# First use of the weights rebuilt in a two-layer trunk on eight cores: five staging tiles throughout, layer 0 cast twice, w_out outside the ring

## What was changed

- **Staging.** Five tiles in all: the old five up to step 7, then `lng1`, `lnb1`, `mlg`, `mlb`, `mt`.
- **Layer 0's parts** (32, and four xq) are cast at their first use and not written back; in steps 8 to 15 they are loaded as f32 and cast again, and written back then. From step 16 on they are loaded as bf16.
- **w_out** leaves the ring. Layer 0's pieces are cast into `wo` itself (steps 1 to 8) and written back from there by two DMAs at step 12; layer 1's are cast into `mtb` and written back from it, one a step in steps 10 to 21. There is no `load_out` at step 10.
- **Casts** for unit s+1 stand at the end of GpSimd's step s, before `rstd`; the other casts of step s after `halo_in`. `store_parts` becomes `write_back`, called before a staging tile is used again and once a step.
- **Memory.** Sequence 0's second half is loaded in step 0, normalised in step 1 and transposed in step 2; the k and w parts are used in steps 2 to 5. For later sequences the halves are loaded in steps 22 and 25 (54 and 57, 86 and 89), the affine is two steps and the transposes three steps later, the affine before `halo_in`; k and w are used two a step in steps 28 to 31 (60 to 63, 92 to 95). On TensorE they stand at the end of a step, and their copies at the start of ScalarE's next step. ScalarE's scale stands after `unit_decay`, VectorE's shift after `unit_scan`.
- **Start.** The weights of zf are the first load; x of block 0 comes in four DMAs, and the first projection waits for each when it needs it.

The diff, cut to its core:

```diff
         for f in range(len(self.cast_list)):
-            t = f % 5 if f < early else f % 2
+            t = (0, 1, 2, 3, 4)[f % 5] if f < early else (0, 1, 5, 6, 7)[f % 5]
...
+    def is_cast(self, part):
+        if part[0] in ("k", "w"):
+            return part[1] == 0
+        return part[1] < (8 if part[0] else 16)
+    def goes_back(self, part):
+        return self.is_cast(part) and (part[0] != 0 or part[1] >= 8)
...
-    k.stage = [k.lng[1], k.lnb[1]] + k.xres
+    k.stage = [k.lng[1], k.lnb[1]] + k.xres + [k.mlg, k.mlb, k.mt]
...
     def cast(part):
+        f = k.cast_no[part]
+        pool.wait_ge(S[f"stage{k.stage_of[f]}"], 16 * k.stage_turn[f])
+        if part[:2] == ("o", 0):
+            half, g = divmod(part[2], 6)
+            out = k.wo[:, half, 2 * g:2 * g + 2, :].rearrange("p k f -> p (k f)")
+        elif part[:2] == ("o", 1):
+            out = k.mtb[:]
+            pool.wait_ge(*k.full("mt", 0, 1))
+            pool.wait_ge(S["bounce"], 16 * part[2])
...
+        if s >= 8 and k.memory_rows(s, 2):
+            memory_affine(*k.memory_rows(s, 2))
         if k.has_unit(v):
             halo_in(v)
-        if s > 8:
-            for part in k.casts[s]:
-                cast(part)
-        if k.memory_rows(s, 2):
-            memory_affine(*k.memory_rows(s, 2))
+        for part in k.other_casts(s):
+            cast(part)
         if j == 4 and it + 1 < k.nsb:
             load_x(it + 1)
-        if s < 8:
-            for part in k.casts[s + 1]:
-                cast(part)
+        for part in k.unit_casts(s + 1):
+            cast(part)
         if k.out_tile(s):
             rstd(k.out_tile(s))
...
+    def stage(part):
+        f = k.cast_no[part]
+        t = k.stage_of[f]
+        if k.stage_before[f] is not None:
+            write_back(k.stage_before[f])
+            sp.wait_ge(S["recast"], k.stage_before[f] + 1)
+        if t >= 5:
+            sp.wait_ge(S["mtb"], 2)
+        Y.dma_start(out=k.stage[t][:], in_=weights_f32(k, part)).then_inc(S[f"stage{t}"], 16)
...
+        for part in k.other_casts(s):
+            stage(part)
+        if k.other_casts(s - 1) or k.unit_casts(s):
+            write_back(k.cast_no[(k.unit_casts(s) or k.other_casts(s - 1))[-1]] + 1)
         if k.memory_rows(s):
             load_memory(*k.memory_rows(s))
-        for part in parts[4:8]:
+        loads = [part for part in k.other_parts(s) if not k.is_cast(part)]
+        for part in loads[:-1]:
             load_part(part)
         if reload:
             load_out(tile[0], tile[1], 0)
-        for part in parts[8:]:
+        for part in loads[-1:]:
             load_part(part)
...
+        if s == 12:
+            write_back_out()
+        if s == 22:
+            sp.wait_ge(S["recast"], len(k.cast_list))
             load_norm(1)
+            load_affine()
```

More of the change, by code:

```diff
@@ L560, in tensor_program @@
             project((1, v, 3), k.xTb)
+        for part in k.memory_parts(s):
+            if part[0] == "k":
+                memory_keys(part)
+            else:
+                memory_values(part)
 def scalar_program(k, act):
@@ L714, in scalar_program @@
             conv_gate(v - 1)
-        if k.memory_rows(s, 1):
-            memory_norm(*k.memory_rows(s, 1))
+        for part in k.memory_parts(s - 1):
+            if part[0] == "k":
+                memory_keys(part)
+            else:
+                memory_values(part)
         if unit:
@@ L1049, in memory_affine @@
         pool.wait_ge(*k.full("mt", (n - 1) // 2, (n - 1) % 2))
+        pool.wait_ge(S["bounce"], 16 * 12)
         P.tensor_tensor(out=k.mtb[:], in0=k.mt[:], in1=k.mlb[:], op=ALU.add).then_inc(S["mtb"], 1)
-    load_x(0)
+    for c in range(4):
+        P.dma_start(out=k.xTa[0][:, 2 * c:2 * c + 2, :], in_=k.xt_d[2 * c:2 * c + 2, :, 0:ST].rearrange("k p t -> p k t")).then_inc(S[f"x_first{c}"], 16)
     P.memset(k.mhalf[:], -0.5).then_inc(S["mhalf"], 1)
     pool.wait_ge(S["mhalf"], 1)
-    first = k.casts[0]
+    first = k.unit_casts(0)
     for part in first[:2]:
@@ L1102, in sync_program @@
     Y, S = k.nc.sync, k.sem
-    state = {"stored": 0}
-    def store_parts(upto):
-        while state["stored"] <= upto:
-            part = k.first_use[state["stored"]]
-            sp.wait_ge(S["recast"], state["stored"] + 1)
-            n = k.part_no[part]
-            Y.dma_start(out=weights_bf16(k, part), in_=k.wp[n % NPARTS][:].rearrange("p k j -> p (k j)")).then_inc(S[f"back{n % NPARTS}"], 16)
-            state["stored"] += 1
+    done = {"casts": 0}
+    def stage(part):
[7 more added lines that the diff above has]
+        Y.dma_start(out=k.stage[t][:], in_=weights_f32(k, part)).then_inc(S[f"stage{t}"], 16)
@@ new lines, in write_back @@
+    def write_back(upto):
+        for f in range(done["casts"], upto):
+            part = k.cast_list[f]
+            if part[:2] == ("o", 1):
+                sp.wait_ge(S["recast"], f + 1)
+                Y.dma_start(out=weights_bf16(k, part), in_=k.mtb[:]).then_inc(S["bounce"], 16)
+            elif part[0] != "o" and k.goes_back(part):
+                sp.wait_ge(S["recast"], f + 1)
+                n = k.part_no[part]
+                Y.dma_start(out=weights_bf16(k, part), in_=k.wp[n % NPARTS][:].rearrange("p k j -> p (k j)")).then_inc(S[f"back{n % NPARTS}"], 16)
+        done["casts"] = max(upto, done["casts"])
@@ L1136, in load_out @@
     def load_out(l, sb, half):
-        first = k.tile_no[l, sb, 0]
-        if first > 0:
-            sp.wait_ge(*k.full("y", *k.tiles[first - 1], half))
+        sp.wait_ge(*k.full("y", *k.tiles[k.tile_no[l, sb, 0] - 1], half))
+        sp.wait_ge(S[f"wo_back{half}"], 16)
+        sp.wait_ge(S["bounce"], 16 * 12)
         for g in range(2):
-            for q in range(3):
-                home = ("o", l, 6 * half + 3 * g + q)
-                store_parts(k.cast_no[home])
-                sp.wait_ge(*k.written_back(home))
```

193 lines of the change are left out of this document (97 added, 96 removed).

## What the kernel has to compute

```python
kv = layer_norm(mem, mem_ln_g, mem_ln_b) @ w_mem_kv      # once, for both layers
mem_k, mem_v = kv[..., :D_XA], kv[..., D_XA:]
for layer in range(2):
    z = x @ w_in[layer]                                  # 1024 -> 4608
    za, zb, zc, zg, zx = split(z, [1024, 2048, 3072, 4096])
    mix = hgrn2_mixer(za, zb, zc, zg) if layer == 0 else short_conv_mixer(za, zb, zc, zg)
    xa = mem_cross_attn(zx, mem_k, mem_v)
    y = concatenate([mix, xa]) @ w_out[layer]            # 1536 -> 1024
    x = layer_norm(DN_ALPHA * x + y, ln_g[layer], ln_b[layer])
```

## Where the time went without the edit

| | |
|---|---|
| median of 3 runs | 3338.57 us (3336.67 to 3338.93) |
| profiled execution, its own time | 3342.38 us |
| its span, slowest core (core 5) | 3341.1 us; the eight cores 3315.1 to 3341.1 |
| busy, share of the span | PE 94%, PEld 49%, DVE 69%, ACT 57%, POOL 17% |
| PE busy in 40 slices of 84 us, tenths | 5788777, then 9 to the last slice, 7 |
| chain that ended last, by engine | PE 76%, DMA 10%, issue 4%, DVE 4%, ACT 3%, POOL 2% |

### One profiled run, no edit

The page is one execution under the profiler, slowest core; times in us unless marked ns, Lnnn a source line. Parts: engine busy times, 40 slices in busy tenths (PEclk is TensorE's granted clock), DMA queues, the critical chain, the costliest instruction groups (busy, mean ns, idle before and its releaser), DMA issues.

```text
span 3341.1 us, 65708 instructions; the slowest of 8 cores (3315.1 to 3341.1 us)
## 1 busy us (share of the span) xinstructions
PE 3131.0 (94%) x19776; PEld 1640.1 (49%) x19776; DVE 2318.0 (69%) x4336; ACT 1889.7 (57%) x2947; POOL 558.3 (17%) x672
## 2 busy tenths in 40 slices
PE   5788777999999999999999999999999999999997
PEld 3444344555555554555555545555555555555443
DVE  4566565677777777777777777767777777777665
ACT  4556454565656565565656556565565656566533
POOL 4312331111111111111111111111111111111121
PEclk8689898999999999999999999999999999999999
DMA  8966765664656556475665656565565656555553
GB/s 264 290 205 188 234 203 182 190 191 149 204 171 192 188 190 186 145 211 171 190 187 189 188 162 186 174 197 192 187 190 154 187 183 190 185 180 183 178 186 98
DMA packets 293220, 628.23 MB, mean 188 GB/s; under 512 B 27920, under 2 KB 44304, under 8 KB 292880
## 3 DMA queue, kind: packets, MB, share of 16 engines
q1 hardware_dynamic: 276240, 607.26, 56.9%
q0 software_dynamic: 16640, 16.78, 3.7%
HBM read 546.33 MB, written 94.37 MB: 192 GB/s over the span
## 4 chain that ended last, share of the span: by engine, by line
PE 76%; DMA 10%; issue 4%; DVE 4%; ACT 3%; POOL 2%; SPq 1%; DVEq 0%; ACTq 0%; POOLq 0%
PE pbB L378 12%; PE pbA L378 11%; PE pbC L378 10%; PE pbD L378 9%; PE pbC L487 5%; PE pbD L487 5%; PE pbA L487 4%; PE pbB L487 4%; DMA wo<-woutB 3%; PE pbD L388 2%; DMA xres<-w_in 2%; DMA lnb<-w_in 2%; PE pbE L471 2%; PE pbF L475 2%; PE pbC L388 1%
## 5 line engine op out<-in xcount | busy, mean ns | idle before, releaser
L1008 POOL TENSOR_TENSOR lnmv<-lnmv,mhalf 128x1 f32<-128x1 f32 x128 | 185.1, 1446 | 1678.2 <-DVE lnmv L917 1678.2
L378 PE MATMUL pbB<-xTb,wp 128*128 128x512 bf16 x1224 | 289.1, 379 | 0.0
L378 PE MATMUL pbC<-xTb,wp 128*128 128x512 bf16 x1128 | 269.0, 382 | 2.6 <-DVE xres L911 2.6
L378 PE MATMUL pbA<-xTb,wp 128*128 128x512 bf16 x1128 | 268.0, 381 | 0.0
L378 PE MATMUL pbD<-xTb,wp 128*128 128x512 bf16 x1128 | 267.4, 380 | 0.0
L378 PE MATMUL pbA<-xTa,wp 128*128 128x512 bf16 x936 | 230.9, 391 | 24.7 <-DMA xTa<-xt 24.7
L378 PE MATMUL pbB<-xTa,wp 128*128 128x512 bf16 x1000 | 241.9, 386 | 4.9 <-POOL wp L1038 4.4
L950 DVE TENSOR_TENSOR cat_c<-sg,cv 128x512 bf16<-128x512 f32 x128 | 100.1, 782 | 204.6 <-POOL sg L1026 203.6
L378 PE MATMUL pbC<-xTa,wp 128*128 128x512 bf16 x936 | 228.3, 388 | 4.5 <-POOL wp L1038 2.1
L1026 POOL TENSOR_TENSOR sg<-zaf,sg 128x512 f32<-128x512 f32 x128 | 163.7, 1279 | 312.7 <-ACT sg L698 312.7
L926 DVE SCALAR_TENSOR_TENSOR xres<-xres,lnmv,lnb 128x1024 f32<-128x1024 f32 x128 | 166.5, 1301 | 66.5 <-POOL lnmv L1008 66.3
(11 more groups left out here) (189 smaller groups left out, 6564.7 us busy)
## 6 DMA issues: line engine op xcount, KB each, us to landing
wp<-winB SPq DMA_DIRECT2D x1080, 256.0 KB, 3.4
wo<-woutB SPq DMA_DIRECT2D x120, 768.0 KB, 8.5
xres<-x SPq DMA_DIRECT2D x128, 512.0 KB, 4.7
x<-xres SPq DMA_DIRECT2D x64, 512.0 KB, 4.5
y<-xres SPq DMA_DIRECT2D x64, 512.0 KB, 4.0
winB<-wp SPq DMA_DIRECT2D x72, 256.0 KB, 8.5
xTa<-xt POOLq DMA_DIRECT2D x16, 1024.0 KB, 14.9
lng<-w_in SPq DMA_DIRECT2D x29, 512.0 KB, 7.5
```

What stands on the lines that cost most here:

```text
L378: mm = T.matmul(p[:], lhsT=wp[:, kc, :], rhs=xT[:, kc, :], start=(kc == 0), stop=(kc == 7))
L1008: P.tensor_tensor(out=mv[:, 2:3], in0=mv[:, 1:2], in1=k.mhalf[:], op=ALU.pow).then_inc(S["lnrstd"], 1)
```

## On the chip

Faster: a run takes 1.2% less time than it did.

The changed kernel takes 3299.01 us (median of 4 runs, 3294.16 to 3301.33) where the kernel before takes 3338.75 on the same chip (3336.67 to 3339.27): a ratio of 0.988, interval 0.9863 to 0.9897, 39.7 us or 1.2% less. The forecast was 3271, its range 3248 to 3308: the sign was right and the time lies in the range, but of the 67 us forecast 40 came.

A forecast was written before the change was run, and what follows sets the result against it. It took TensorE's waits before 565 us as the bound, longest on `mtb` in steps 18 to 22; terms -7.9, +4.5, -13.1, 0, -60.3, +7.6, +2 sum to -67.2 on 3342.4: 3275.2, or 3271 at the runs' median; range 3248 to 3308.

The forecast's parts named there:

- Start: Step 0 to zf of step 1: only memory half 0 stands before it, so zf starts at 35.2; -7.9 us.
- step 5: Without layer 0's write-backs in steps 0 to 7, step 5 falls to what step 4 takes; -13.1 us.
- memory: Sequence 1's preparation, moved to steps 22 to 28, costs there what it costs in steps 48 to 53; +7.6 us.
- later sequences: Sequences 2 and 3: preparation only moves, costing nothing; w_out reloads behind k loads in steps 30, 62, 94; +2 us.
- Steps 1 to 4: Memory half 1 and the k and w parts move here, where TensorE waits for `sqb`; +4.5 us (0 to +6).
- Steps 8 to 17: Layer 0's f32 loads, casts and writes come here; 61.0 MB at 329 GB/s fits; 0 us (-10 to +20).
- The named wait: Steps 8 to 14: `rstd` stands behind the next unit's four casts, VectorE's normalise waits; casts should be done long before.
- The casts beside VectorE: Rival, chance 0.08: 32 more casts in steps 7 to 14 block VectorE, +33 us, to 3304.
- Steps 18 to 22: Five staging tiles and the memory preparation moved away end the waits on `mtb`; -60.3 us (-64 to -50).
- The floor of 23.41 a step: Steps 18 to 22: TensorE limits, four steps of 23.41 and one of 26.54 are 120.2 us; -64.3 before a margin.
- Two of the signs named for being wrong: TensorE waiting for `wp` casts in steps 8 to 17; `rstd` late behind casts in VectorE's waits.
- DMA binds in steps 8 to 21: Rival, chance 0.20: steps 8 to 17 come to +20 us, steps 18 to 22 to -51; 3300 us.

The follow-up runs named there:

- E7: The changed kernel with the second memory half's ScalarE and VectorE work put behind the waits that pace steps 1 and 2; one run, 3305.94 us.
- E1: The changed kernel with w_out's 3 MB write issued at step 9 instead of step 12; 3293.18 to 3295.07 us, ratio 0.9874.
- E5: The changed kernel with the x load of step 12 issued at step 10 and that of step 20 at step 22; 3303.38 us, ratio 0.99.
- E2: The changed kernel with GpSimd's `rstd` put ahead of the four casts for the next unit; 3317 us, ratio 0.9945.
- E10: The changed kernel with GpSimd's casts of steps 8 to 21 copying 64 of 1024 columns, w_out's layer 0 pieces whole; one run, 3290.21 us.
- E3: The changed kernel with two staging tiles in place of five from step 8 on, and memory rows loaded behind the last cast; 3336.41 and 3336.00 us.
- E4: The kernel before with only the later memory preparation of sequences 1 to 3, k and w two a step; 3319.75 to 3326.01 us, ratio 0.9958.

## Looking back

### Why the prediction was right, and where it was not

**Start, step 5, memory, later sequences: right.** zf of step 1 starts at 33.93, where the sum had 35.2 (before 43.05), and waits for its own cast as forecast; its thf, where the table's row ends, comes 7.6 us earlier. Step 5 loses 12.9. No run takes the write-backs alone away, so that these were its cause is argued and not shown. The moved preparation costs 5.0 to 6.2 of the 7.6, sequences 2 and 3 nothing clear (-0.6 and +0.7).

**Steps 1 to 4: mis-sized.** +6 to +7 in place of +4.5, whose upper end was +6. ScalarE's pieces ahead of `sqb` were charged their own duration. In the trace the wait also cost clock (the projection behind the 7.1 us wait took 3.62 us), and E7 puts 1.1 us on the placement; the longer part of the wait is ScalarE's for VectorE's `Dt`, which the sum left out, and its cause stays open.

**Steps 8 to 17: the step that failed.** "61.0 MB at 329 GB/s is 185 us of 202: it fits" took a mean over ten steps and one rate for all bytes. The bytes did fit: there were 54.9 MB, at a mean share of 0.83, and the stretch still grew by 14 to 16 us. A mean says nothing of the fullest steps: the idle DMA of steps 8 to 11 (share 0.68) went unused while steps 12 and 13 ran at 0.99; that steps 12 to 15 hold most of it, the prediction said itself before it set the term to 0. And the x load, whose 1.05 MB stood among the 61.0 and so for 3.2 us, takes 9.5 us of DMA time; its 2.10 MB of f32 alone would have been 6.4 us at 329. E1 and E5 show that w_out's write and the x load, met by unit 13's loads, make 7 to 9 of the 11.1 us that steps 12 and 13 grew by; how much a lead of "about a step" would absorb was supposed and not read from a row. The named wait came where it was named, `rstd` behind casts, 9.61 us; with the loads in time it goes (E1, E5), and `rstd` ahead of the casts is worse (E2).

**The casts beside VectorE**, a rival at 0.08 and up to +33 us, were real at a smaller size: E10 takes 10.5 us off steps 8 to 17 and 3.5 off steps 18 to 20. Part of these casts were there before, so not all of it is the change's, and in steps 8 to 17 not all of it need be VectorE's.

**Steps 18 to 22: right in mechanism, 11 to 14 us too large.** Both causes given are at work, and neither suffices (E3, E4). The floor of 23.41 a step left out the casts' hold on VectorE (3.5 us in steps 18 to 20, E10), and the 4 us for late rows and the x load were too few: step 21 lasted 7.4 over the floor, 5.7 of it the wait for a layer 0 part that landed 22 us after its issue, among an x load and five f32 loads; with the x load elsewhere it lasts 24.3 (E5). The 2 us of step 22 belong to the preparation's 7.6. Last, the basis was core 5's trace, 184.5 us in these steps; the median of the cores was 179.7.

**The signs.** No wait on `mtb`, step 5 under 20, DMA share over 0.9 in steps 12 and 13: seen (steps 14 and 15 had 0.90). Steps 18 to 22 near 124 us at clock 1.00: 135 at 0.97. Two of the signs named for being wrong came too: TensorE waits for `wp` casts in step 12, VectorE for `rstd` behind casts. The other two didn't: the DMA share is 0.85 in steps 18 to 22, and later steps grew by less than 7.6. The rival "DMA binds in steps 8 to 21", given 0.20 and 3300 us with +20 and -51 for the two parts, comes nearest: measured are 3299, +16 and -49. Its mechanism, not the forecast's, is what the runs bear out in steps 12, 13 and 21 (E1, E5), not throughout: in steps 18 to 20 it is the casts (E10). The time lies in the range because the range took in this rival; the forecast's own 3258 to 3286 it missed. On the rate, the Trainium skill (HBM Reference, "Specifications (TRN2)") gives some 358 GB/s a core. The prediction took 329 for the best of the trace, which it isn't: later on the kernel before has 16 us at 383 with the share at 1.03. Steps 12 and 13, with an x load in them, had 284 at 0.99, so that neither figure was the rate there.

```profile
2293.60:2309.60 16.00, 14.81 (x132) 9.14 (x130) 11.04 (x25) 8.63 (x14) 1.50 (x2) 1.00 1.03 383
```

### What to carry over

Price a DMA by the engine time that its queue's row shows, not by its counted bytes, and ask for the fullest two steps, not for the mean of ten: a queue that is tied to a ring of buffers can't spend the slack of an earlier step. Look for what is issued just ahead of the loads that matter, in the same queue. When a load is moved out of a full stretch, name the transfer that it will meet where it lands; here an x load cost 6 to 9 us wherever it was issued (step 20, 22 or 17).

### What the runs showed of the hardware

- The x load (GpSimd's queue, f32 to bf16) wrote 1.05 MB in 9.5 us of all 16 DMA engines, 110 GB/s by the bytes that the profile counts, while SyncE's queue beside it moved 304 GB/s; by the packet they took 146 and 133 ns. Over the whole kernel an x load took 7.6 us (3.7% of 3300.3 us, 16 blocks).
- VectorE's instructions and GpSimd's casts of a 128 x 1024 part hold each other up: 0.69 to 1.46 us, 0.28 to 1.11 us, and the cast from 1.04 to 1.50.
- An ordinary step without casts came out at 23.41 us, as the median of the cores, in every kernel traced (steps 33 and 35, to 0.01), so that there a step's median tells apart 1 us where the times of runs couldn't tell apart 4; early steps spread more (steps 1 and 2 from 37.2 to 38.6 with the same program).
